# A hybrid decoder layer: ScalarE's order within a state-space step, and two groups per weight tile in the first feed-forward

**Profiler page.** How to read it: one execution, slowest core, us unless ns; L and a number is a source line. 1 busy time by engine, 2 the same in 40 slices (tenths; PEclk the granted TensorE clock), 3 DMA queues, 4 the chain that set the end, 5 groups by cost and what they waited for, 6 DMA issues and landing times. The chain is left out here.

```text
span 4911.2 us, 75514 instructions; the slowest of 8 cores (4891.4 to 4911.2 us)
## 1 busy us (share of the span) xinstructions
PE 4325.6 (88%) x27476; PEld 2085.1 (42%) x27476; DVE 2014.0 (41%) x2751; ACT 1947.2 (40%) x3007; POOL 488.0 (10%) x374
## 2 busy tenths in 40 slices
PE   6899999969999995777777778749999979999999
PEld 2344444435555552333333333324444434444444
DVE  1222222215787785555555555542222212222221
ACT  1222222217888784666656666641111121111111
POOL 0000000000000000332232332320000000000000
PEclk9999999989999997988998988969999989999999
DMA  9855555553333321123132231236566344555553
GB/s 206 214 176 179 180 182 182 175 105 65 48 53 55 51 45 61 61 68 81 58 79 65 65 86 61 65 118 224 196 216 219 132 169 176 187 177 194 194 184 142
DMA packets 221959, 637.87 MB, mean 130 GB/s; under 512 B 56608, under 2 KB 117152, under 8 KB 180640
## 3 DMA queue, kind: packets, MB, share of 16 engines
q1 hardware_dynamic: 113504, 447.37, 26.3%
q0 software_dynamic: 75808, 120.66, 12.6%
q10 hardware_dynamic: 32288, 65.01, 3.9%
HBM read 607.90 MB, written 117.96 MB: 148 GB/s over the span
## 5 line engine op out<-in xcount | busy, mean ns | idle before, releaser
L194 PE MATMUL ps<-f_h,f_gw 128*128 128x512 bf16 x2816 | 670.4, 381 | 30.7 <-DVE f_h L303 15.8
L199 PE MATMUL ps<-f_h,f_uw 128*128 128x512 bf16 x2816 | 669.5, 381 | 10.8 <-DMA f_uw<-w_u 10.0
L322 DVE TENSOR_TENSOR f_act<-f_sg,ps 128x512 bf16<-128x512 bf16 x352 | 241.4, 687 | 988.6 <-PE ps L199 865.0
L215 PE MATMUL ps<-f_act,f_dw 128*128 128x512 bf16 x2816 | 617.0, 381 | 23.2 <-DVE f_act L322 14.1
L277 ACT ACTIVATE f_sg<-ps 128x512 bf16<-128x512 f32 x352 | 209.4, 597 | 912.5 <-PE ps L194 912.3
L979 PE MATMUL ps<-hT,wx 128*128 128x512 bf16 x1024 | 302.5, 456 | 193.4 <-ACT rawb L1049 167.4
L194 PEld LDWEIGHTS ps<-f_h,f_gw 128*128 128x128 bf16 x2816 | 276.1, 98 | 369.9 <-issue 43.1
L215 PEld LDWEIGHTS ps<-f_act,f_dw 128*128 128x128 bf16 x2816 | 275.3, 98 | 362.6 <-issue 36.7
L199 PEld LDWEIGHTS ps<-f_h,f_uw 128*128 128x128 bf16 x2816 | 276.3, 98 | 347.1 <-issue 18.3
L986 PE MATMUL ps<-rawb,diag 128*128 128x512 bf16 x768 | 217.7, 431 | 97.8 <-ACT xsT L1056 87.1
L1215 POOL TENSOR_TENSOR Dm<-acsrow,tab 128x1024 f32<-128x1024 f32 x128 | 245.5, 1919 | 438.4 <-DMA acsrow<-acsT 331.4
(11 more groups left out here) (183 smaller groups left out, 6030.1 us busy)
## 6 DMA issues: line engine op xcount, KB each, us to landing
acsrow<-acsT SPq DMA_DIRECT2D x128, 512.0 KB, 5.7
f_dw<-wb_late SPq DMA_DIRECT2D x32, 1408.0 KB, 8.2
wbr<-wb_late SPq DMA_DIRECT2D x32, 1280.0 KB, 7.0
f_gw<-wb_late SPq DMA_DIRECT2D x40, 1024.0 KB, 6.2
f_uw<-wb_late SPq DMA_DIRECT2D x40, 1024.0 KB, 7.9
f_dw<-wb_d SPq DMA_DIRECT2D x28, 1408.0 KB, 9.7
f_gw<-wb_g SPq DMA_DIRECT2D x35, 1024.0 KB, 5.9
f_uw<-wb_u SPq DMA_DIRECT2D x35, 1024.0 KB, 7.8
```

The source lines that it names most:

```text
L194: i = T.matmul(pg, gw[w % 2][:, c, ms], H[:, c, :], start=c == 0, stop=c == 7)
L199: i = T.matmul(pu, uw[w % 2][:, c, ms], H[:, c, :], start=c == 0, stop=c == 7)
L215: i = T.matmul(P[DB[(8 * g + m) % 3]], dw[d % 2][:, kc, m2 * 128:m2 * 128 + 128], act[:, kc, :], start=kc == 0, stop=kc == NJ - 1)
L322: V.tensor_tensor(out=act[:, j, :], in0=sg[j % 2][:, :], in1=P[(j % 2) * 2 + 1], op=ALU.mult).then_inc(s["act"], 1)
```

**Starting point.**

| | before |
|---|---|
| median of 3 runs | 5244.62 us |
| the three runs | 4914.85, 5244.62, 5538.68 us |
| the profiled execution's own time | 4913.09 us |
| its span on the slowest core | 4911.2 us |
| TensorE matmul busy | 4325.6 us (88%) |
| VectorE busy | 2014.0 us (41%) |
| ScalarE busy | 1947.2 us (40%) |
| GpSimd busy | 488.0 us (10%) |
| mean granted TensorE clock, cores | 0.947 to 0.950 |

**Task.**

```python
x = x + 0.5 * swiglu(rmsnorm(x, ffn1_norm), w_gate, w_up, w_down)       # 1024 -> 2816 -> 1024
h = rmsnorm(x, mix_norm)
q, k, v, z, xBC, dt, g_attn, g_ssd = split(h @ w_in)
a = attention_branch(q, k, v) @ w_attn_branch
# state-space branch, in chunks of 128 tokens, 4 groups of 8 heads
xBC = silu(causal_depthwise_conv(xBC, conv_w, conv_b))                  # 4 taps
diff = a_cs[..., :, None] - a_cs[..., None, :]
decay = exp(where(causal, diff, -inf))
y_diag = einsum('bcgls,bcgjls,bcgjp->bclgjp', C @ B.T, decay, x * dt)
y_off = einsum('bclgn,bcgjpn,bcgjl->bclgjp', C, prev_states, exp(a_cs))
s = group_rmsnorm((y_diag + y_off + x * d_skip) * silu(z)) @ w_ssd_branch
x = x + (sigmoid(g_attn) * a + sigmoid(g_ssd) * s) @ w_out
x = x + 0.5 * swiglu(rmsnorm(x, ffn2_norm), w_gate2, w_up2, w_down2)
```

**Modification.** In the first feed-forward, groups 0 and 1 form one pass: each weight tile serves a column block of group 0 and then of group 1, and the first pass is the one in which the weights are cast and stored. Group 1's activations lie in a part of hT that is not yet in use, as does the input of group 2. The other groups keep a pass each. In the state-space stage, ScalarE's evacuations of the parts are put before, between and behind the exponentials and copies of a step; the four scalings of a finished block on VectorE are made in one step (kk 1) and not in two, and the store of the block goes one chunk later into SyncE's queue.

```diff
+    PASSES = ([(0, 1)] if raw else []) + [(g,) for g in GS if g > 1]
+
+    def pos(g, j):
+
+        return 2 * j + g if g < 2 else NJ * g + j
+
+    def dpos(g, m):
+        return 2 * m + g if g < 2 else 8 * g + m
+
     def jend(w):
 
-        return (w // 6) * NJ + min(4 * (w % 6 + 1), NJ)
+        last = min(4 * (w % 6 + 1), NJ) - 1
+        return pos(w // 6 + 1, last) + 1
+
+    def dend(d):
+        return dpos(d // 4 + 1, 2 * (d % 4) + 1) + 1
...
+        x2 = hT[:, :, 2560:3584].bitcast(F32)
+
+        def x_of(g):
+            return x2 if g == 2 else xg[g % 2]
+
+        def act_of(g, j):
+            if g == 1:
+                return hT[:, j % 8, 1024 + 512 * (j // 8):1536 + 512 * (j // 8)]
+            return act[:, j, :]
...
             norm_sum(GS[0])
-            for g in GS:
-                H = h[g % 2]
-                for jb in range(6):
-                    w = 6 * g + jb
-                    for jj in range(WID[jb] // 128):
-                        j = 4 * jb + jj
-                        J = NJ * g + j
-                        pg, pu = P[(j % 2) * 2], P[(j % 2) * 2 + 1]
-                        ms = slice(jj * 128, jj * 128 + 128)
...
+            for gs in PASSES:
+                g0, g1 = gs[0], gs[-1]
+                for j in range(NJ):
+                    for g in gs:
+                        if g == 1 and j == 0:
+                            norm_sum(1)
+                        column(g, j, 6 * (g1 - 1) + j // 4, j % 4 == 0 and g == g0)
+
+                    if mix and j == 3 and g0 > 0:
+                        mix_sum(0 if g0 == 2 else g0 - 1)
+                    if mix and j == 7 and g0 == 2:
+                        mix_sum(1)
                 for mp in range(4):
-                    d = 4 * g + mp
-                    if mp == 1 and g + 1 in GS:
...
                     T.wait_ge(*landed("d", d))
-                    for m2 in range(2):
-                        m = 2 * mp + m2
-                        if 8 * g + m >= 3:
-                            T.wait_ge(s["res"], 8 * g + m - 2)
-                        if m == 0:
-                            T.wait_ge(s["act"], NJ * g + NJ)
-                        for kc in range(NJ):
-                            i = T.matmul(P[DB[(8 * g + m) % 3]], dw[d % 2][:, kc, m2 * 128:m2 * 128 + 128], act[:, kc, :],
-                                         start=kc == 0, stop=kc == NJ - 1)
-                        i.then_inc(s["dn"], 1)
+                    for m in (2 * mp, 2 * mp + 1):
+                        for g in gs:
+                            down(g, m, d)
...
+            if raw:
+                load(1)
+            for g in PASSES[0]:
+                for c in range(8):
+                    square(g, c)
+                norm_rs(g)
+            for gs in PASSES:
+                g0, g1 = gs[0], gs[-1]
+                for j in range(NJ):
+                    for g in gs:
+                        J = pos(g, j)
                         A.wait_ge(s["gate"], J + 1)
                         if J >= 2:
                             A.wait_ge(s["act"], J - 1)
-                        A.activation(out=sg[j % 2][:, :], in_=P[(j % 2) * 2], func=AF.Silu).then_inc(s["sg"], 1)
-                        if j == 14 and g + 1 in GS:
-                            if g >= 1:
-                                A.wait_ge(s[f"st{(g - 1) % 2}"], 16 * ((g - 1) // 2 + 1))
-                                if mix:
-                                    A.wait_ge(s["mh"], 8 * g)
-                            load(g + 1)
-                    if jb == 0 and g > 0 and mix:
-                        mix_rs(g - 1)
-                if g + 1 in GS:
+                        A.activation(out=sg[J % 2][:, :], in_=P[J % 2 * 2], func=AF.Silu).then_inc(s["sg"], 1)
...
+                        square(g1 + 1, c)
+                    norm_rs(g1 + 1)
+                for g in gs:
+                    A.wait_ge(s["res"], dpos(g, 7) + 1)
+                    A.dma_start(out=dstv[:, :, g % 8 * 512:g % 8 * 512 + 512], in_=x_of(g)[:, :, :]).then_inc(s[f"st{g % 2}"], 16)
...
+                        V.tensor_tensor(out=act_of(g, j), in0=sg[J % 2][:, :], in1=P[J % 2 * 2 + 1],
+                                        op=ALU.mult).then_inc(s["act"], 1)
+                    if mix and g0 == 2 and 4 <= j < 8:
+                        mix_h(0, 2 * j - 8)
+                        mix_h(0, 2 * j - 7)
+                    elif mix and g0 == 2 and 9 <= j < 13:
+                        mix_h(1, 2 * j - 18)
+                        mix_h(1, 2 * j - 17)
+                    elif mix and g0 > 2 and 5 <= j < 13:
+                        mix_h(g0 - 1, j - 5)
...
+            for gs in PASSES:
+                pas = gs[-1] - 1
                 for jb in range(6):
-                    w = 6 * g + jb
+                    w = 6 * pas + jb
...
@@ -1061,23 +1112,27 @@
 
             for t in STEPS:
                 n, kk = (t + 6) // 4, (t + 6) % 4
-
-                if 0 <= t + 2 < NC:
-                    if kk != 3:
-                        decay(t + 2)
+                ps = PARTS[kk] if n < NB else ()
+                front, mid, back = 0 <= t + 2 < NC, 0 <= t - 1 < NC, 0 < t + 1 < NC and (t + 1) % 32 > 0
+
+                if kk == 2 and front:
+                    decay(t + 2)
+                part(n, ps[:1])
+                if kk < 2 and front:
+                    decay(t + 2)
+                part(n, ps[1:2])
+                if front:
                     keys(t + 2)
-                if 0 <= t - 1 < NC:
+                part(n, ps[2:-1])
+                if mid:
                     squares(t - 1)
+                if back:
+                    state(t + 1)
+                part(n, ps[2:][-1:])
+                if kk == 3 and front:
+                    decay(t + 2)
                 if t >= 6 and kk == 0:
                     norm_rs(n - 3)
-                if n < NB:
-                    part(n, PARTS[kk][:-1])
-                if 0 < t + 1 < NC and (t + 1) % 32:
-                    state(t + 1)
-                if n < NB:
-                    part(n, PARTS[kk][-1:])
-                if kk == 3 and 0 <= t + 2 < NC:
-                    decay(t + 2)
...
-            def norm(b, hps):
+            def norm(b):
                 g = b // 8
                 V.wait_ge(s["yrs"], b + 1)
-                for hp in hps:
+                for hp in range(4):
                     nc_ = V_SSN + 4 * g + hp
...
-                if t >= 6 and kk < 2:
-                    norm(n - 3, (0, 1) if kk == 0 else (2, 3))
+                if t >= 6 and kk == 1:
+                    norm(n - 3)
...
-                if f >= 10 and f % 4 == 2:
+                if f >= 11 and f % 4 == 3:
                     b = f // 4 - 2
                     Y.wait_ge(s["yn"], 4 * b + 4)
                     Y.dma_start(out=ynv[:, 4 * (b // 8):4 * (b // 8) + 4, (b % 8) * 512:(b % 8) * 512 + 512],
```

More of the change, by code:

```diff
@@ L155, in ffn @@
         rstd = [k.sbuf(f"f{n}_rstd{i}", [128, 512], F32, st) for i in range(2)]
+        x2 = hT[:, :, 2560:3584].bitcast(F32)
[5 more added lines that the diff above has]
+            return act[:, j, :]
         def pe():
             def norm_sum(g):
-                if g >= 2 and mix:
+                if g >= 3 and mix:
                     T.wait_ge(s["mln"], g - 1)
@@ L168, in mix_sum @@
             def mix_sum(g):
-                T.wait_ge(s["ln"], min(g + 2, 8))
+                T.wait_ge(s["ln"], min(max(g, 1) + 2, 8))
                 if g >= 1:
                     T.wait_ge(s["mln"], g)
-                T.wait_ge(s["msq"], 8 * g + 8)
+                T.wait_ge(s["msq"], 8 * max(g, 1) + 8)
                 for c in range(8):
@@ L175, in mix_sum @@
                 i.then_inc(s["mns"], 1)
-            norm_sum(GS[0])
-            for g in GS:
-                H = h[g % 2]
-                for jb in range(6):
-                    w = 6 * g + jb
-                    for jj in range(WID[jb] // 128):
-                        j = 4 * jb + jj
-                        J = NJ * g + j
-                        pg, pu = P[(j % 2) * 2], P[(j % 2) * 2 + 1]
-                        ms = slice(jj * 128, jj * 128 + 128)
[L187 to L200, removed]
-                    if jb == 0 and g > 0 and mix:
-                        mix_sum(g - 1)
@@ new lines, in column @@
+            def column(g, j, w, first):
+                J = pos(g, j)
+                ms = slice(j % 4 * 128, j % 4 * 128 + 128)
+                if first:
+                    T.wait_ge(*landed("g", w))
+                if j == 0:
+                    T.wait_ge(s["h"], 8 * g + 8)
+                if J >= 2:
+                    T.wait_ge(s["act"], J - 1)
+                for c in range(8):
+                    i = T.matmul(P[J % 2 * 2], gw[w % 2][:, c, ms], h[g % 2][:, c, :], start=c == 0, stop=c == 7)
+                i.then_inc(s["gate"], 1)
+                if first:
+                    T.wait_ge(*landed("u", w))
+                for c in range(8):
```

(129 more changed lines are left out.)

**Effect.** Faster: a run takes 3.6% less time than it did.

| | before | after |
|---|---|---|
| the profiled execution's own time | 4913.09 us | 4735.75 us |
| its span on the slowest core | 4911.2 us | 4734.1 us |
| TensorE matmul busy in it | 4325.6 us | 4250.4 us |
| mean granted TensorE clock, cores | 0.947 to 0.950 | 0.965 to 0.969 |
| median of all timed runs | 5079.84 us (4 runs) | 4940.18 us (4 runs) |

The ratio of after to before is 0.9642, with a 95% interval of 0.9614 to 0.967: the change makes the kernel 3.6% faster. Both medians are mixed from two kinds of executions, since in some the cores of a die run at a lower granted clock (0.83 to 0.86 in those of the kernel after) and the kernel takes 5140 us or more, and the ratio leaves those out. Three executions of the kernel after took 4735.64, 4735.75 and 4745.25 us.

The account below looks back on a forecast made before the run. The prediction took TensorE to be held by ScalarE's copies in the state-space stage and by float32 weights in the first feed-forward's first group. It summed 4913 - 138 - 30 = 4745 us, between 4670 and 4850.

Parts of the forecast that it names:

- state-space term: State-space stage: a little over half of TensorE's 7.9 us a block of waits won, 4.3 us a block, 138 us.
- feed-forward term: First feed-forward: two groups on each weight tile win most of 42 us, less some 12 us given back; 30 us taken.
- the base of the sum: Whole kernel: the 4913 us from which the predicted gains of 138 and 30 us were subtracted.
- The place of the copies: State-space step: first copy put into ScalarE's idle time, 5.7 us earlier; TensorE waits some 2 us, not over 5.
- what the input of group 1 and its norm give back at the start: First feed-forward: group 1's input and norm stand uncovered at the start and give back some 12 us.
- the 42 us that the weights were said to cost there: First feed-forward, first group: 984 matmuls held by float32 weights for 260 us would take 218 at the later pace.
- The way to the other side: State-space stage: later keys and joined scalings delay 128 steps by 2 us, 256 us; about 5000 us, slower given 0.04.

**Why the prediction was right in its direction and wrong in its terms.**

The prediction was faster by 168 us, at 4745 us, as a state-space term of 138 us and a feed-forward term of 30. The profiled execution took 4735.75 us, 177 us less than the one before. That this sum came so near is luck: it counted 30 us of waits too many, left out 72 us of faster matmuls, and counted 30 us in the feed-forward that weren't there. The median of the timed runs, 4940.18 us, lies outside the range of 4670 to 4850. There the step that failed is the base of the sum: it was the profiled execution of the kernel before, 4913 us, less than any timed run of it (4914.85 to 5538.68 us), while their median was 5079.84 us (5244.62 us in the three that were known), and the range left no room for that spread.

**The main cause** of the measured gain is ScalarE's order of work within a state-space step. TensorE writes the projections and convolutions into two PSUM banks and waits for ScalarE's copies out of them. With the whole change TensorE's idle time in the stage fell from 294 to 186 us and its busy time from 1046 to 975 us. The whole change of the state-space stage, alone, gave a ratio of 0.963, all of the gain. The new order alone took the stage from 1336.9 to 1222.2 us on one core, 115 of the 180 us won there, and halved TensorE's wait for the projections' copies (147.2 to 76.5 us in the same 1100 us). The other two parts, four scalings in one VectorE step and a store one chunk later, took it on to 1156.4 us, but with the old order they made it 1434.7 us: they pay only because the order has changed. On a core where nearly all matmuls are recorded (core 5), the new order alone took 75 us off TensorE's idle time and 38 us off its busy time, and the scalings then 29 and 28. Which of the moves within the new order does it wasn't tried one by one; that it is the copies ahead of the exponentials is read from the waits.

**The place of the copies: right.** The prediction said that the first copy had no need to stand behind the exponentials and that TensorE's wait of over 5 us would shrink to some 2. It measured 2.28 us where it had been 5.50. One detail was off: ScalarE does not take the first copy as soon as it is idle, but waits 2.43 us more for a small copy by VectorE, in 27 blocks. That small copy stands behind a product that waits for an exponential, so the first copy still hangs on one.

**The size of the state-space term: mis-sized.** The prediction took 4.3 us a block of four steps, 138 us; the stage became 183 us shorter, 5.7 us a block. Of these, waits are 108 us, 3.4 us a block, less than was taken. The term that was missing is the clock: 72 us, 2.2 us a block, came off the busy time of the same matmuls. The granted clock of the stage rose from 0.89 to 0.96 of full, that is, more of its time at 2.4 and less at 1.2 GHz. Before, the first 8 matmuls behind a wait of 5.70 us took 3.57 us; after, 8 behind a wait of 2.28 us took 1.89 us in 14 of 30 blocks, while in 14 others the 16 still took 4.9 us or more, most of them behind the same 2.28 us. On average a projection's matmul came from 464 to 405 ns. The Trainium skill, in TensorE: Matmul & The Clock Gate, section Loop structure matters more than you think, warns that a long DMA wait between matmuls lets the array go cold, to its lower clock. The trace agrees, with these numbers, for waits that are for ScalarE's copies and not for a DMA. The busy time of TensorE had been taken as fixed.

**The feed-forward term: 30 us predicted, none measured.** With the feed-forward's part alone the ratio was 0.9998 (0.9985 to 1.001). The step that failed is what the input of group 1 and its norm give back at the start, taken as some 12 us; the 42 us that the weights were said to cost there were too large as well, since they were reckoned from the pace of the matmuls and the waits for weights measured 24 us. The DMA waits that the change was to remove (24 us: 10.0 and 0.8 for up tiles, 9.1 for down tiles, 4.0 for gate tiles) are gone, but group 1's first column waited 19.6 us for squares and 7.3 us for the norm's scaling, both idle, and its matmuls then ran at the lower clock. The reason is the order of arrival: the 2 MB of input were asked for at about 5 us and landed 55.7 us later, beside casting loads and stores of weights that TensorE couldn't use yet, and from 60 to 120 us the DMA share was 0.26. This was tried: with the second pair of weight tiles held until that input had landed, it landed after 35.9 us, the wait of 19.6 us was 0.7 us, and the feed-forward ended 16 to 22 us earlier, by core. The Trainium skill, in Trainium Kernel Development and Optimization, section Key Constraints, says that transfers asked for by SyncE, ScalarE and GpSimd share the same 16 DMA engines and interleave; the trace agrees, as holding back two transfers of one queue sped up the transfer of another by 16 to 20 us, by core. A smaller part came at the end of the pass: ScalarE starts its 16 squares of the output only when the last down block is done, and TensorE waited 5.84 us at group 2 behind them. From 30 to 590 us the trace records 2342 matmuls after and 2337 before, so nothing was won.

**The way to the other side: not taken, but real.** It was that the later keys and the four scalings in one step would delay the chain by 2 us a step, 256 us in all. With the new order this doesn't happen: the scalings in one step took 54 us off the stage. With the old order the scalings and the later store made the kernel about 100 us slower than before. ScalarE waited 3.57 us for VectorE at the keys with the convolutions' copies behind them, and TensorE waited up to 6.1 us for these, where the longest wait had been 3.0.

**What to carry to other kernels.**

On an in-order engine that serves several others, put what TensorE waits for ahead of what can slip, and check every item of its queue for what it waits on: here a wait of ScalarE of 3.57 us for VectorE stood ahead of a copy, and TensorE's wait for that copy grew from 2.95 to 5.92 us. Don't price the parts of such a change one by one: the same two parts won 66 us with one order and cost 98 with the other. When waits of several us in front of matmuls go, count the matmuls behind them too, from rows at both clocks. When a first pass is given more work per byte, look at which input must land first, and hold back the transfers that nobody can use yet.

**What the runs showed of the hardware that I had not expected.**

VectorE's product of two SBUF tiles takes 0.68 us alone and 2.35 us beside a GpSimd instruction. In the kernel before, VectorE and GpSimd:

```profile
2605.19 2.35 DVE L1121 TENSOR_TENSOR MT<-Eb,CBm 128x1024 bf16<-128x1024 bf16 x1 [7.06 <-ACT Eb L1020]
...
2612.31 0.68 DVE L1121 TENSOR_TENSOR MT<-Eb,CBm 128x1024 bf16<-128x1024 bf16 x1
```

```profile
2605.09 1.90 POOL L1215 TENSOR_TENSOR Dm<-acsrow,tab 128x1024 f32<-128x1024 f32 x1 [2.54 <-ACT Eb L1020]
```

GpSimd's instruction starts 0.10 us earlier and ends at 2606.99; VectorE's ends 0.55 us after that. The Trainium skill, in SBUF — State Buffer, section Who interferes with whom, says that a VectorE instruction with two SBUF inputs contends with a GpSimd instruction that reads SBUF, and that the ports that they share are an exclusive lock; these rows agree. It bears on the change: in the kernel after, too, this product starts just behind GpSimd's (2.34 us at 2626.74), and the small copy by VectorE and the first of ScalarE's copies stand behind it.
